# w_down's split tiles 192 bytes further in wider buffers, mix gates in the scores' place, sums of squares folded on VectorE

### What is the reference?

```python
def _rmsnorm(x, g):        # norms "0" and "1" of the first block; the same form serves the second
    y = x * rsqrt(mean(square(x), axis=-1) + 1e-6)
    return y * g

# first block
u = _rmsnorm(h, norm_pre)                                # norm "0"
h = h + _rmsnorm(_rglru_mixer(u, ...), norm_post)        # norm "1"
h = h + sigmoid(h @ ple_w_gate) * (p @ ple_w_proj)
# second block
h = rmsnorm(x, g[0])                                     # norm "2"
gates = sigmoid((h @ w_gate) + b_gate)
mixed = sum(gates * up, axis=2) @ w_out
x = x + rmsnorm(mixed, g[1])                             # norm "out"
h = rmsnorm(x, g[2])                                     # norm "3"
m = square(relu(h @ w_up)) @ w_down
x = x + rmsnorm(m, g[3])                                 # by row, not touched
```

### Which lines change?

The buffers w_hi and w_lo get a pitch of 1088 columns in place of 1024, and w_down's tiles are written to and read from them 48 columns (192 bytes) further on. To make room, `rstd_diag` goes, `gates` is laid over `score`, `left` and `ahead`, `mask` and `ahead` change places, and the buffers of the first block's recurrence lie 2048 bytes lower in their region. VectorE adds the last two squares of the norms "1" and "out" too, and folds the two halves of `squares` into one, so that two matmuls are left for each norm's sum. The row of a norm is made by two matmuls with the reciprocal column, broadcast, as stationary operand and the identity streaming, in place of the diagonal and one matmul with ones. The stages of the last recurrence chunk (c = 3) stand at steps 1, 2, 3, 5 and 7 after its gate in place of 1 to 5, and its gated products at 9 in place of 6.

```diff
@@
 
 WCOLS = 1024
 CHUNK = 512
+DOWN_SHIFT = 48
+WPITCH = WCOLS + 64
 N_STAGE = 4
 N_SPLIT = 4
 AHEAD = N_SPLIT - 1
@@
         self.ks = ks
         self.cols = cols
         self.last = i + ks == chunk.kts
+        self.shift = DOWN_SHIFT if chunk.kind == "down" else 0
 
 
 class Plan:
@@
         p.at(2 * j - AHEAD, "gain1", j)
     for j in range(n_pairs):
         p.at(j + 3, "square0", j)
+    p.at(10, "fold", "0")
     p.at(11, "sums", "0")
     p.at(16, "decay_start")
     odds = list(range(15, 0, -2))
@@
     elif name == "i_gate":
         c = args[1]
         for n, stage in enumerate(("decays", "tanhs", "one_less", "root_m", "scans")):
-            p.at(step + n + 1, stage, c)
+            p.at(step + (n + 1 if c < 3 else (1, 2, 3, 5, 7)[n]), stage, c)
         if c < 3:
             conv(c + 1, 6 if c < 2 else 8)
         for b in range(2):
-            p.at(step + (11, 11, 13, 6)[c] + b, "gated", 2 * c + b)
+            p.at(step + (11, 11, 13, 9)[c] + b, "gated", 2 * c + b)
     elif name == "gate":
         p.at(step + 1, "silu", args[1])
     elif name == "gated":
         p.at(step + 1, "g_low", args[0])
     elif name == "y_last" and args[1] == "1":
-        p.at(step + 1, "y_sums", "1")
-        p.at(step + 1, "cols", "1")
-        p.at(step + 2, "y_row", "1")
+        p.at(step + 1, "sums", "1")
         for j in range(KT // 2):
             p.at(step + 2 + 2 * j, "residual1", j)
     elif name == "ple":
@@
             for b in range(2):
                 p.at(step + 2 * n + b + 1, stage, c, b)
         if c == 3:
+            p.at(step + 6, "fold", "2")
             p.at(step + 7, "sums", "2")
     elif name == "split_x":
         p.at(step + 1, "u2_low", *args)
     elif name == "sums":
-        p.at(step + 1, "cols", args[0])
-        p.at(step + 2, "row", args[0])
+        later = 0 if args[0] == "1" else 1
+        p.at(step + later, "cols", args[0])
+        p.at(step + 1 + later, "row", args[0])
     elif name == "tail":
         p.at(step + 1, "spread")
     elif name == "pool":
@@
         for j in range(KT // 2):
             p.at(step + max(2 * j - 1, 0), "residual3", j)
             p.at(step + KT - 2 + 5 * j // 8, "square3", j)
+        p.at(step + KT + 2, "fold", "3")
         p.at(step + KT + 3, "sums", "3")
     elif name == "up":
         p.at(step + 1, "hidden", *args[1:])
@@
         y_base = cursor[0]
         y = fixed("y", [P, KT, T])
         stage = fixed("stage", [P, N_STAGE, WCOLS])
-        w_hi = fixed("w_hi", [P, N_SPLIT, WCOLS], F32R)
-        w_lo = fixed("w_lo", [P, N_SPLIT, WCOLS], F32R)
+        w_hi = fixed("w_hi", [P, N_SPLIT, WPITCH], F32R)
+        w_lo = fixed("w_lo", [P, N_SPLIT, WPITCH], F32R)
         vec = fixed("vec", [P, VEC_COLS])
         cst = fixed("cst", [P, CST_COLS])
         ones = fixed("ones", [P, P])
@@
         rstd_u = fixed("rstd_u", [P, T])
         rstd_col = fixed("rstd_col", [P, TOK_TILES])
         chunk_sums = fixed("chunk_sums", [P, D // CHUNK, TOK_TILES])
-        rstd_diag = fixed("rstd_diag", [P, TOK_TILES, P])
         squares = fixed("squares", [P, 2 * T])
         sp = fixed("sp", [P, 4, KT])
         wi = fixed("wi", [P, TOK_TILES, IDX_HEADS])
@@
         xb = at("xb", [P, 4, T + CONV_W - 1], F32, o)
         p32 = at("p32", [P, 2 * T], F32, o)
         p_hi, p_lo = pair("p", 2, o + 2048)
-        o += 4160
+        o += 4160 - 2048
         xc = at("xc", [P, 4, T], F32, o + 2048)
         xc_hi, xc_lo = pair("xc", 4, o + 6144)
         t_buf = at("t_buf", [P, 4, T], F32, o + 6144)
@@
         o += 5120
         score = at("score", [P, TOK_TILES, T], F32, o)
         left = at("left", [P, T], F32, o + 2048)
-        mask = at("mask", [P, TOK_TILES, T], BF16, o + 3072)
-        ahead = at("ahead", [P, TOK_TILES, T], F32, o + 4096)
+        ahead = at("ahead", [P, TOK_TILES, T], F32, o + 3072)
+        mask = at("mask", [P, TOK_TILES, T], BF16, o + 5120)
         prob_t = [at(f"prob_t{i}", [P, 4, P], F32, o + 6144 + 2048 * i) for i in range(2)]
         prob = [at(f"prob{i}", [P, 2 * T], F32, o + 10240 + 2048 * i) for i in range(2)]
         relu = [at(f"relu{i}", [P, 2 * T], F32, o + 10240 + 2048 * i) for i in range(2)]
         onehot = at("onehot", [BUCKETS, REV], F32, o + 6144)
         rev = at("rev", [HEADS, REV], F32, o + 7680)
         table = at("table", [BUCKETS, HEADS], F32, o + 9216)
-        gates = at("gates", [P, 4, T], F32, o + 14336)
+        gates = at("gates", [P, 4, T], F32, o)
 
         gain3_row = at("gain3_row", [P, D], F32, region_c + MLP // 2 // P * T * 4)
 
@@
              "down_sum", "down_last"), ("tail", "kv")))
         evac_a = Signal(sem("evac_a"), evacuations(("y", "y_last", "pp", "ple", "kv", "pool_out", "down"), ()))
 
+        folded = Signal(sem("folded"), norms)
         sums_made = Signal(sem("sums_made"), norms)
         root_made = Signal(sem("root_made"), norms + [("end", t_) for t_ in range(TOK_TILES)])
-        diag_made = Signal(sem("diag_made"), norms)
+        inverted = Signal(sem("inverted"), norms)
         row_made = Signal(sem("row_made"), norms)
         rstd_made = Signal(sem("rstd_made"), [("0",), ("2",), ("3",)])
         squared = Signal(sem("squared"), [stage for step in sorted(plan.table) for stage in square_events(plan, step)])
@@
                     e.wait_ge(second_half_in, 16)
                 if n >= N_SPLIT:
                     e.wait_ge(tile_done, n - N_SPLIT + 1)
-                e.activation(w_hi[:, buf, a:b], stage[:, slot, a:b], ACT.Copy).then_inc(w_hi_made.up(n, h), 1)
+                e.activation(w_hi[:, buf, tile.shift + a:tile.shift + b], stage[:, slot, a:b], ACT.Copy
+                             ).then_inc(w_hi_made.up(n, h), 1)
 
             def split_tile(n):
                 for h in range(2 if n == 0 else 1):
@@
                              scale=1.0 / D).then_inc(root_made.up(key), 1)
 
             def row(key):
+                if key == "1":
+                    return
                 e.wait_ge(row_made.sem, row_made.at(key))
                 if key == "2":
                     e.wait_ge(evac_v.sem, evac_v.at("gate", 3, 1))
@@
                 for h in range(2 if n == 0 else 1):
                     a, b = (h * tile.cols // 2, (h + 1) * tile.cols // 2) if n == 0 else (0, tile.cols)
                     e.wait_ge(w_hi_made.sem, w_hi_made.at(n, h))
-                    e.tensor_tensor(w_lo[:, buf, a:b], stage[:, slot, a:b], as32(w_hi[:, buf, a:b]), ALU.subtract
+                    to = slice(tile.shift + a, tile.shift + b)
+                    e.tensor_tensor(w_lo[:, buf, to], stage[:, slot, a:b], as32(w_hi[:, buf, to]), ALU.subtract
                                     ).then_inc(w_lo_made.up(n, h), 1)
 
             def gained_lo(norm, kt):
@@
                 for d in range(2):
                     gained_lo("1", 2 * j + d)
 
+            def fold(key):
+
+                if key in ("1", "out"):
+                    for b in range(2):
+                        e.wait_ge(squared.sem, squared.at("last", key, b))
+                        if b:
+                            e.wait_ge(own.sem, own.n)
+                        else:
+                            e.wait_ge(summed.sem, summed.raised)
+                        e.tensor_tensor(squares[:, :], squares[:, :], tmp[2 + b][:, :], ALU.add).then_inc(own.up(), 1)
+                    e.wait_ge(own.sem, own.n)
+                else:
+                    e.wait_ge(summed.sem, summed.raised)
+                e.tensor_tensor(squares[:, 0:T], squares[:, 0:T], squares[:, T:2 * T], ALU.add).then_inc(folded.up(key), 1)
+
             def cols(key):
                 e.wait_ge(root_made.sem, root_made.at(key))
-                e.reciprocal(rstd_col[:, :], rstd_col[:, :]).then_inc(own.up(), 1)
-                e.wait_ge(own.sem, own.n)
-                e.tensor_tensor(rstd_diag[:, :, :], c_of("ident").unsqueeze(1).broadcast_to([P, TOK_TILES, P]),
-                                rstd_col[:, :].unsqueeze(2).broadcast_to([P, TOK_TILES, P]), ALU.mult
-                                ).then_inc(diag_made.up(key), 1)
+                e.reciprocal(rstd_col[:, :], rstd_col[:, :]).then_inc(inverted.up(key), 1)
 
             def decay_start():
                 e_, z_, z2_, s_ = (sp[:, i, :] for i in range(4))
@@
                         gain1(*args)
                     elif name == "square0":
                         add_squares(("0", *args), args[0] == 0)
+                    elif name == "fold":
+                        fold(*args)
                     elif name == "cols":
                         cols(*args)
                     elif name == "decay_start":
@@
                         for b in range(2):
                             add_squares((*args[1:], b), args[2] == b == 0)
                     elif name == "y_last":
+                        fold(args[1])
                         if args[1] == "out":
                             cols(args[1])
                     elif name == "residual1":
@@
 
```

(54 more changed lines are left out.)

### What did one profiled run look like?

One profiled execution on the slowest core, in us unless ns is written; L12 is line 12 of the kernel. 1 busy time (PEld: TensorE's weight loads), 2 busy tenths in 40 slices (PEclk: granted clock), 3 DMA queues, 4 the chain that ended last, 5 costly groups with the idle time before them and its releaser, 6 DMA issues.

```text
span 1941.8 us, 34522 instructions
## 1 busy us (share of the span) xinstructions
PE 1918.9 (99%) x15122; PEld 1847.8 (95%) x15122; DVE 1163.2 (60%) x1372; ACT 964.0 (50%) x1211; POOL 0.2 (0%) x4
## 2 busy tenths in 40 slices
PE   8999999999999999999999999999999999999997
PEld 8999999999999999999999999999988889998886
DVE  6777766765866756555555555675544445555544
ACT  6777755554444544444444445465543445444442
POOL 0000000000000000000000000000000000000000
PEclk9999999999999999999999999899999999999999
DMA  7566565555544665666665656466655566665553
GB/s 268 175 194 189 184 209 169 185 187 187 174 153 150 187 200 192 195 195 195 189 197 181 207 194 196 145 209 179 194 187 193 193 191 194 194 196 194 189 192 130
DMA packets 191606, 365.62 MB, mean 188 GB/s; under 512 B 11320, under 2 KB 17760, under 8 KB 191328
## 3 DMA queue, kind: packets, MB, share of 16 engines
q1 hardware_dynamic: 189728, 360.59, 58.4%
q10 hardware_dynamic: 1728, 2.83, 0.5%
HBM read 361.27 MB, written 2.11 MB: 187 GB/s over the span
## 4 chain that ended last, share of the span: by engine, by line
PE 98%; DVE 1%; ACT 0%; issue 0%; DMA 0%; DVEq 0%; ACTq 0%
PE acc L1858 92%; PE misc L1858 5%; ACT w_hi L809 0%; DVE w_lo L1268 0%; DMA vec<-in_vec 0%; PE misc L2147 0%; PE misc L2124 0%; DVE y L1718 0%; DVE hs L1395 0%; ACT u_hi L817 0%; DVE tmp L1718 0%; DVE y L1673 0%; DVE tmp L1405 0%; ACT t_buf L911 0%; ACT a_buf L906 0%
## 5 line engine op out<-in xcount | busy, mean ns | idle before, releaser
L1268 DVE TENSOR_TENSOR w_lo<-stage,w_hi 128x1024 fp32r<-128x1024 f32 (+1 forms) x681 | 828.0, 1220 | 694.4 <-ACT w_hi L809 694.0
L809 ACT ACTIVATE w_hi<-stage 128x1024 fp32r<-128x1024 f32 (+1 forms) x681 | 715.6, 1057 | 789.9 <-PE acc L1858 757.0
L1858 PE MATMUL acc<-u_hi,w_hi 128*128 128x256 f32 x3056 | 851.6, 279 | 9.9 <-DVE w_lo L1268 7.2
L1858 PE MATMUL acc<-u_lo,w_hi 128*128 128x256 f32 x3056 | 848.0, 277 | 0.0
L1858 PE MATMUL acc<-u_hi,w_lo 128*128 128x256 f32 x3056 | 847.9, 277 | 0.0
L1858 PEld LDWEIGHTS acc<-u_hi,w_hi 128*128 128x128 f32 x3056 | 575.4, 188 | 13.8 <-DVE w_lo L1268 7.2
L1858 PEld LDWEIGHTS acc<-u_hi,w_lo 128*128 128x128 f32 x3056 | 576.7, 189 | 0.0
L1858 PEld LDWEIGHTS acc<-u_lo,w_hi 128*128 128x128 f32 x3056 | 575.8, 188 | 0.1
L1858 PE MATMUL acc<-w_hi,hid_lo 128*128 128x512 f32 x512 | 201.7, 394 | 0.0
L1858 PE MATMUL acc<-w_lo,hid_hi 128*128 128x512 f32 x512 | 200.7, 392 | 0.0
L1858 PE MATMUL acc<-w_hi,hid_hi 128*128 128x512 f32 x512 | 198.7, 388 | 0.0
(11 more groups left out here) (245 smaller groups left out, 2080.5 us busy)
## 6 DMA issues: line engine op xcount, KB each, us to landing
stage<-in_w_up SPq DMA_DIRECT2D x128, 512.0 KB, 3.8
stage<-in_w_down SPq DMA_DIRECT2D x128, 512.0 KB, 3.5
stage<-in_w_in SPq DMA_DIRECT2D x104, 512.0 KB, 3.4
stage<-in_w_gate SPq DMA_DIRECT2D x96, 512.0 KB, 3.8
stage<-in_a_in SPq DMA_DIRECT2D x63, 512.0 KB, 4.1
stage<-in_w_branch SPq DMA_DIRECT2D x48, 512.0 KB, 4.5
stage<-in_a_out SPq DMA_DIRECT2D x32, 512.0 KB, 4.4
stage<-in_ple_gate SPq DMA_DIRECT2D x32, 512.0 KB, 4.4
```

Source lines behind the costliest of these rows:

```text
L809: e.activation(w_hi[:, buf, a:b], stage[:, slot, a:b], ACT.Copy).then_inc(w_hi_made.up(n, h), 1)
L1268: e.tensor_tensor(w_lo[:, buf, a:b], stage[:, slot, a:b], as32(w_hi[:, buf, a:b]), ALU.subtract).then_inc(w_lo_made.up(n, h), 1)
L1858: return e.matmul(o_, lhs, rhs, start=start, stop=stop, skip_group_check=True)
```

### What were the times without the change?

| | before |
|---|---|
| median of three runs | 1939.29 us (1936.08 to 1940.17) |
| profiled execution | 1944.09 us, span 1941.8 us, granted clock 0.994 |
| TensorE (PE) busy | 1918.9 us, 99% |
| TensorE weight loads (PEld) busy | 1847.8 us, 95% |
| VectorE (DVE) busy | 1163.2 us, 60% |
| ScalarE (ACT) busy | 964.0 us, 50% |
| chain that ended last | PE 98%, DVE 1%, all else under 1% |
| DMA | 365.62 MB, mean 188 GB/s |

### What was expected?

The prediction took TensorE, busy for 99% of the span, to bound the kernel. Gains of 4 (norms), 1.3 (recurrence steps) and 1 (new address) sum to 6.3 us, giving 1933.5 us, range 1924 to 1939 us.

### Did it help?

New time over old: 0.9979, so close to no change.

The changed kernel takes 1933.45 us (median of 19 runs, 1932.06 to 1936.03), the kernel before 1937.56 us (19 runs, 1934.80 to 1942.82): 4.1 us less, ratio 0.9979, 95% interval 0.9973 to 0.9986. In 10 further runs beside others on one chip it took 1933.64 us against 1936.72 us, ratio 0.9985 (0.9975 to 0.9994).

What follows compares the result with a forecast made beforehand.

Steps and rivals of the forecast that it cites:

- TensorE's stream sets the time, so instructions taken out of it count at their own pace: Whole kernel: where TensorE's stream is full, an instruction taken out shortens the kernel by its own pace; TensorE busy 99%.
- The norms: Sums of squares at the five norms: 20 TensorE records in place of 72, with the diagonal gone, together about 4 us.
- Behind w_out the forecast: Norm behind w_out: about 0.3 us won on the sums, and the diagonal's 0.43 us goes as well.
- The recurrence steps: Last recurrence chunk: spreading it over more steps can take away TensorE's 1.3 us wait for w_lo.
- The 192 bytes: New address of w_down's tiles: 2 us over 1,536 matmuls looks particular to w_down, half counted, 1 us gain.
- The strongest other side: All five norms: folds queue behind VectorE's w_lo, TensorE waits 1 to 2 us at each, giving about 1941 us.
- The 1 in 10 for a w_down stream at 213 ns: w_down: new address lets 512 columns stream in 213 ns, 21 us would go; chance 1 in 10, outside the range.

### Why the total came out as predicted, and which steps did not

The main cause of the 4.1 us is the new form of the norms, in it the fold of the sums of squares, which takes 52 small records out of TensorE's stream. With the old norms put back and all else changed the kernel took 1941.82 us, a ratio of 1.0013 (1.0001 to 1.0025) to the kernel before, where the whole change has 0.9979 (1933.45 against 1937.56 us). In the traces the old norms cost TensorE 5.7 us: 2.2 at the norm behind a_out, 1.0 in the gap behind w_out and 1.2 right behind that gap, and 0.4 at each of the other three. The steps of the last recurrence chunk add 2.2 us to the gain, and the 192 bytes give 3.4 us of it back: 5.7 + 2.2 - 3.4 is 4.5.

- **TensorE's stream sets the time, so instructions taken out of it count at their own pace: right.** At the norm behind a_out twenty records fewer were worth 2.2 us of stream, against some 2 forecast.
- **The norms, 4 us forecast, 5.7 measured: right in kind, too small.** Behind w_out the forecast was 0.3 us for the sums and 0.43 for the diagonal, and 0.96 to 1.08 came. The rest goes with the clock: the matmuls that make the norm's row took 0.72 us in seven profiles with the folds, 0.86 and 1.23 us in the two where the clock fell sooner, and 1.23 us with the old norms, while at the kernel's first norm, at full clock, the old form took 0.43 us and the new one 0.44. Missed was the clock behind the gap too: over the 70 us around it the mean granted clock was 0.95 in place of 0.93, and the first 384 matmuls of w_up took 46.77 us in place of 48.01. These 1.2 us are those of one pair of traces, and all profiles together give 0.2 to 1.7; that the shorter gap is the reason is not shown. The Trainium skill's page "TensorE: Matmul & The Clock Gate" (section "Wait — 56ns, not 53.3ns?") gives the two clocks as 1.2 and 2.4 GHz. The trace agrees: in the kernel before, behind the old sums of a_out's norm, where the clock also fell, matmuls of 256 columns are 0.21 us from one to the next at a granted clock of 0.50, and 0.11 us at 1.00.
- **The recurrence steps, 1.3 us forecast, 2.2 measured.** Spreading VectorE's work of the last recurrence chunk over more steps was to take away TensorE's wait for w_lo (the rest of the weights). The wait went, as forecast. The stretch is 2.2 us shorter (73.5 us in place of 75.7), because the trace counts as busy what was a thin stream around the waits. With the old steps put back alone the wait was 1.4 us again, the stretch 77.5 us and the kernel 1936.88 us; 1.8 us of that were a slow pace behind the wait.
- **The 192 bytes, 1 us of gain forecast: wrong, in sign.** The forecast took the new address of w_down's tiles for something that w_down alone feels. In w_down it was even too careful: 225.7 ns a matmul in place of 227.8, 3.3 us over 1,536 matmuls. But the w_up stage that follows w_down's first half went from 113.0 to 117.4 ns a matmul, some 6.7 us over its 1,536, in all six profiles of kernels with w_down's first half shifted and w_up not (in one of them up to a break that was put into the stage), and in none of the three with neither moved. With the shift taken back alone the kernel took 1930.57 us (ratio to the kernel before 0.9954), and with the shift in w_down's last stage only, where no w_up follows, 1929.19 us (0.9955).
- **The strongest other side, 1 to 2 us of waiting at each of the five norms because VectorE's folds queue behind its w_lo: did not come.** TensorE waited for a fold once, 1.9 us behind w_out, and the 2.59 us of sums and the 0.43 us of diagonal that went were longer.
- **The 1 in 10 for a w_down stream at 213 ns: did not come.** The best was 225.7 ns. The Trainium skill's page "TensorE: Matmul & The Clock Gate" (section "Back-to-back issue gap") has N/2.4 + 2.5 ns for the isolated gap, which as an estimate gives 109 ns for 256 columns and 216 ns for 512; the measured streams are slower, 113.0 and 225.7 ns at best. The same section gives about 131 ns for 512 columns in a sustained stream; the float32r streams of this kernel are nowhere near it, and the measurement decides.

So the agreement of the time (1933.5 us forecast, from a sum that gives 1933.0, and 1933.45 measured) is luck, as it rests on misses that cancel: norms and recurrence steps were worth about 2.6 us more than forecast, the shift some 4.4 us less, and the kernel before was 1.7 us faster in 19 runs than in the first three (1937.56 and 1939.29 us). The gain is 0.21%, and its interval leaves open whether it is over 0.2%.

What makes a stream slow is shown only in part. It is a state and not an address alone: eight small matmuls in the middle of the slow stage ended it, 117.2 ns ahead of them and 113.0 ns behind, though the same eight ahead of the stage left it at 117.5 ns. It is not free of the address either: with w_up's own tiles 192 bytes further the pace was 119.6 ns, with w_down shifted and without. And what ran before has a part, as w_down at its old place fell to 232 ns behind that w_up. Why, and at what offsets, stays open. That the state comes by chance too is seen in two profiles of the changed kernel: ahead of any shifted tile, the last part of w_up's first half ran at 87 matmuls in 10 us in one and 90 to 91 in the other. The kernel before ran ple_gate's first chunks at 117 ns in its profile (427 matmuls in 50 us) where the changed one had 113 (443). This and a fall of the clock to 0.66 in 5 us just ahead of it are some 6 us. That execution took 1944.09 us, 6.5 above the kernel's median, so they are most likely no part of the measured gain; no second profile of that kernel shows it.

### What carries over to other kernels?

Where TensorE is never idle, compare matmuls per 100 us stage by stage and not only its busy share: here one stage lost 4% and another won 1% with TensorE's share at 99% before and after. A move of buffers that helps the stage it is made for can set the pace of the next; try it per stage, and keep it at most where nothing follows (1929.19 us here, against 1933.64 us with the move in every w_down tile). Against no move at all that won 1.67 us in the trace, and nothing that the run times show (ratios of 0.9955 and 0.9954). Many tiny matmuls between full ones are worth folding on an engine with time to spare: where the fold ended before TensorE asked for it, ten of them fewer were worth 2.2 us.

### What did the runs show of the hardware that was not expected?

- TensorE's pace of float32r matmuls with 256 columns and a weight load each has levels, at a granted clock of 1.00 and with no idle time: 113.0, 117.4 and 119.6 ns. They go with the record of the weight loads, 188 ns for all, 192 ns for one of the three of a product, 192 ns for all. The level holds for a hundred microseconds and more. At 117.4 ns it is not always the same load: in five profiles that of the low part of the tokens on w_hi, in one, with small matmuls put in ahead of the stage, that of the high part on w_lo.
- The Trainium skill's page "TensorE: Matmul & The Clock Gate" (section "Step-by-step: what each phase is for") has two separate SBUF read ports, so that a weight load takes no read bandwidth from the running matmul. In these runs longer weight loads and slower matmuls came together, 192 with 119.6 ns and 188 with 113.0; no run here shows through what.
- The stretch of 3,474 matmuls at the end took 570.58 us in two kernels without shift and 574.03 us in three with it, each to the hundredth, so a level of pace is no noise of the measurement. A second profile of one of the three took 575.83 us, with a slow pace already ahead of w_down.
- A break of 1.68 us in the stream paid for itself in one trace: 572.4 us with it and 574.0 us without. The run times don't show it (1933.83 us, ratio 0.9976, beside 0.9979 without the break).
